# Weight units and modulation tiles stored in DRAM as two halves of 4 KB rows

**Profile.** The page is one execution under the profiler, slowest core; times in us unless marked ns, Lnnn a source line. Parts: engine busy times, 40 slices in busy tenths (PEclk is TensorE's granted clock), DMA queues, the critical chain, the costliest instruction groups (busy, mean ns, idle before and its releaser), DMA issues.

```text
span 1382.4 us, 16308 instructions; the slowest of 8 cores (1367.5 to 1382.4 us)
## 1 busy us (share of the span) xinstructions
PE 1271.0 (92%) x6679; PEld 960.2 (69%) x6679; DVE 910.6 (66%) x1036; ACT 524.7 (38%) x766; POOL 198.2 (14%) x176
## 2 busy tenths in 40 slices
PE   8999999999999999899999999899999997676665
PEld 7788788877888888788887788777877753221211
DVE  4576789878887877679978888835353213643333
ACT  5443544435545433454443544532433221110101
POOL 0000144400003000032520000300000001332220
PEclk9999999999999999999999999999999998555555
DMA  9999967996699699985999399859889899999996
GB/s 273 333 335 318 338 215 254 333 304 219 214 334 333 193 338 329 328 302 187 326 305 327 108 329 341 294 194 353 293 291 329 275 333 331 330 332 336 333 340 252
DMA packets 61369, 408.94 MB, mean 296 GB/s; under 512 B 6480, under 2 KB 10704, under 8 KB 13168
## 3 DMA queue, kind: packets, MB, share of 16 engines
q1 hardware_dynamic: 50816, 332.92, 72.3%
q0 software_dynamic: 10480, 75.00, 16.1%
HBM read 407.37 MB, written 0.26 MB: 295 GB/s over the span
## 4 chain that ended last, share of the span: by engine, by line
PE 45%; DMA 31%; DVE 17%; ACT 3%; issue 2%; POOL 1%; SPq 0%; POOLq 0%; ACTq 0%; DVEq 0%
PE ps L667 19%; DMA ring<-in_stream 11%; DMA BIG<-in_u_rows,BIG 11%; DVE wl L1925 6%; PE ps L934 5%; DMA BIG<-in_ada 4%; PE ps L922 3%; PE ps L904 3%; DMA aring<-in_ada 3%; DVE aring L1943 3%; PE ps L938 2%; PE ps L702 2%; DMA aring<-in_stream 2%; ACT wh L1294 2%; PE ps L875 1%
## 5 line engine op out<-in xcount | busy, mean ns | idle before, releaser
L1925 DVE TENSOR_TENSOR wl<-ring,wh 128x2048 fp32r<-128x2048 f32 (+1 forms) x132 | 302.2, 2290 | 112.7 <-ACT wh L1294 111.5
L1294 ACT ACTIVATE wh<-ring 128x2048 fp32r<-128x2048 f32 (+2 forms) x149 | 263.9, 1776 | 234.1 <-PE ps L667 102.1
L667 PE MATMUL ps<-wh,hhl 128*128 128x512 f32 (+1 forms) x1344 | 313.5, 385 | 10.3 <-ACT wh L1294 4.6
L667 PEld LDWEIGHTS ps<-wh,hhl 128*128 128x128 f32 x1344 | 246.9, 189 | 60.2 <-issue 8.0
L702 PE MATMUL ps<-hhl,wh 128*128 128x512 f32 x768 | 183.5, 391 | 5.3 <-ACT wh L1294 5.2
L702 PEld LDWEIGHTS ps<-hhl,wh 128*128 128x128 f32 x768 | 141.1, 188 | 33.4 <-issue 6.1
L667 PE MATMUL ps<-wl,hhl 128*128 128x512 f32 (+1 forms) x672 | 161.4, 382 | 0.0
L1294 ACT ACTIVATE BIG<-ps 128x256 f32<-128x256 f32 (+3 forms) x136 | 72.7, 541 | 231.7 <-PE ps L938 77.4
L1294 ACT ACTIVATE BIG<-BIG 128x256 f32<-128x256 f32 (+7 forms) x139 | 60.3, 434 | 256.2 <-DVE BIG L2581 159.2
L1943 DVE SCALAR_TENSOR_TENSOR aring<-aring,BIG 128x2048 f32<-128x2048 f32 x64 | 146.4, 2289 | 13.8 <-DMA aring<-in_ada 13.8
L1764 POOL TENSOR_TENSOR BIG<-BIG 128x256 f32<-128x256 f32 x48 | 86.1, 1795 | 416.7 <-DVE BIG L1935 416.7
(11 more groups left out here) (288 smaller groups left out, 1257.7 us busy)
## 6 DMA issues: line engine op xcount, KB each, us to landing
ring<-in_stream SPq DMA_DIRECT2D x156, 1024.0 KB, 13.5
aring<-in_ada SPq DMA_DIRECT2D x64, 1024.0 KB, 12.7
BIG<-in_ada SPq DMA_DIRECT2D x32, 1024.0 KB, 12.4
BIG<-in_stream SPq DMA_DIRECT2D x28, 1024.0 KB, 12.3
aring<-in_stream SPq DMA_DIRECT2D x18, 1024.0 KB, 10.0
X<-in_stream SPq DMA_DIRECT2D x7, 1024.0 KB, 7.9
ring<-in_stream SPq DMA_DIRECT2D x8, 640.0 KB, 14.6
ring<-in_stream SPq DMA_DIRECT2D x8, 512.0 KB, 14.8
```

The costliest lines, as they stand in the source:

```text
L667: last = mm(ps[:, 2 * pair + t, 0:cols], lhs[:, k, tok], rhs[:, s % 2, w], start=s == 0 and kk == 0 and j == 0, stop=s == R - 1 and kk == ...
L1294: return nc.scalar.activation(o, i, func, **kw)
L1925: return tt(blocks(wl[:, c % 2, :], cols), blocks(ring[:, c, :], cols), blocks(wh[:, c % 2, :].bitcast(F32), cols), ALU.subtract)
```

**Timings so far.**

| what | value |
|---|---|
| time, median of 3 runs | 1369.2 us (1367.93 to 1371.4) |
| span of the profiled execution, slowest core | 1382.4 us (cores 1367.5 to 1382.4) |
| TensorE / VectorE / ScalarE / GpSimd busy | 92% / 66% / 38% / 14% |
| TensorE weight loads busy | 69% |
| moved by DMA | 408.94 MB, mean 296 GB/s |
| SyncE's queue (hardware) | 332.92 MB, 72.3% of the 16 DMA engines' span |
| GpSimd's queue (software) | 75.00 MB, 16.1% |
| chain that ended last | TensorE 45%, DMA 31%, VectorE 17% |

**Reference program.**

```python
# x: 256 tokens x 2048, float32
for l in range(2):                      # two mixer layers, each about 6144 + 2048 columns of weights
    h = _rms_norm(x, g_pre); proj = h @ w_in[l]
    y = concat(o_a, o_b, o_c) @ w_out[l]         # three kinds of attention
    x = x + _rms_norm(y, g_post)
# one more block, modulated by a condition vector
mod = silu(c) @ w_ada + b_ada           # w_ada: 2048 x 12288, 96 MB
shift1, scale1, gate1, shift2, scale2, gate2 = split(mod)
h = rmsnorm(x, g) * (1 + scale1) + shift1
x = x + gate1 * (mixer(h @ w_in_2) @ w_out_2)
h2 = rmsnorm(x, g) * (1 + scale2) + shift2
x = x + gate2 * peer_ffn(h2, w_q, sub_keys, w_u[experts], w_v[experts])   # 128 experts of each token
return rmsnorm(x, g_final)
```

**Modification.** The host stores each 1 MB unit and each modulation tile as two halves: first columns 0 to 1023 of all 128 rows, then columns 1024 to 2047. The load writes the same SBUF bytes as before, now with 256 pieces of 4 KB in place of 128 pieces of 8 KB. Three kinds of load stay in size and pieces: the very first unit, already two loads of half the columns; units of which only the first 1024 columns are used; and the last group of token-major weights of each layer, of which 320 of 512 columns in each block are used and which keep the old layout in DRAM.

```diff
+            def in_halves(slot):
+
+                return slot.rearrange("p (h c) -> p h c", h=2)
+
...
                 if s:
-                    sp.dma_start(ring[:, s, :], stream[s]).then_inc(w_ready[s], 16)
+                    sp.dma_start(in_halves(ring[:, s, :]), stream[s].rearrange("h p c -> p h c")).then_inc(w_ready[s], 16)
                 else:
-                    sp.dma_start(ring[:, 0, 0:UNIT // 2], stream[0][:, 0:UNIT // 2]).then_inc(w_first, 16)
-                    sp.dma_start(ring[:, 0, UNIT // 2:], stream[0][:, UNIT // 2:]).then_inc(w_ready[0], 16)
+                    sp.dma_start(ring[:, 0, 0:UNIT // 2], stream[0, 0]).then_inc(w_first, 16)
+                    sp.dma_start(ring[:, 0, UNIT // 2:], stream[0, 1]).then_inc(w_ready[0], 16)
...
-                    sp.dma_start(ada_slot[k % ADA_SLOTS], ada[k]).then_inc(a_ready[k % ADA_SLOTS], 16)
+                    sp.dma_start(in_halves(ada_slot[k % ADA_SLOTS]), ada[k].rearrange("h p c -> p h c")).then_inc(a_ready[k % ADA_SLOTS], 16)
...
-            def used(slot, u):
-
+            def load(u):
+
+                slot_left(u)
+                slot, src = slots[slot_of(u)], stream[u]
                 at = u % (LAYER_G * R)
                 if u < G_MIX * R and (TM_G - 1) * R <= at < TM_G * R:
-                    return blocks(slot, TM_END)
-                if u < G_MIX * R and LAT_AT < at < LAT_AT + R:
-                    return slot[:, 0:LAT_U]
-                return slot
-
-            def load(u):
-
-                slot_left(u)
-                sp.dma_start(used(slots[slot_of(u)], u), used(stream[u], u)).then_inc(slot_ready[slot_of(u)], 16)
+                    whole = src.rearrange("h p c -> (h p c)").rearrange("(p c) -> p c", p=P)
+                    to, of = blocks(slot, TM_END), blocks(whole, TM_END)
+                elif u < G_MIX * R and LAT_AT < at < LAT_AT + R:
+                    to, of = slot[:, 0:LAT_U], src[0]
+                else:
+                    to, of = in_halves(slot), src.rearrange("h p c -> p h c")
+                sp.dma_start(to, of).then_inc(slot_ready[slot_of(u)], 16)
...
+def halves(units):
+
+    return np.ascontiguousarray(units.reshape(-1, P, 2, UNIT // 2).swapaxes(1, 2))
+
+
+def stream_layout(units):
+
+    out = halves(units)
+    for l in range(LAYERS):
+        last = slice((l * LAYER_G + TM_G - 1) * R, (l * LAYER_G + TM_G) * R)
+        out[last] = units[last].reshape(R, 2, P, UNIT // 2)
+    return out
```

More of the change, by code:

```diff
@@ L2670, in weight_stream @@
     assert s.shape[0] == GROUPS * R, (s.shape, GROUPS * R)
-    return s
+    return stream_layout(s)
 def fill(spec, width, values):
@@ L2717, in host @@
     return {
-        "stream": weight_stream(a), "ada": np.ascontiguousarray(ada), "cond": np.ascontiguousarray(rep(a["c_2"])), "small": small,
+        "stream": weight_stream(a), "ada": halves(ada), "cond": np.ascontiguousarray(rep(a["c_2"])), "small": small,
         "const1": None, "const2": None,
```

**Estimate beforehand.** The prediction took transfers in the first stages of the two layers as the bound; 3% more rate on 276 us of loads saves some 8 us, with no loss elsewhere, giving 1361 us, range 1345 to 1384 us.

**Effect.** The edit cost 0.6% of the run time.

| | time | runs |
|---|---|---|
| before | 1370.89 us median | 21 |
| with the change | 1379.22 us median | 21 |

The ratio is 1.006, with a 95% interval of 1.0034 to 1.0087: slower, by about 8 us. The profiled execution after took 1392.38 us, its slowest core 1389.4 us.

What follows compares the result with a forecast made beforehand.

Steps and rivals of the forecast that it cites:

- the kernel waits on these loads in the first stages of the two layers: First stages of both layers, not all later ones: transfers bind; from 50 to 100 us SyncE's queue fills 99.6% of DMA time.
- The 276 us on the chain: Chain that ended last: unit and modulation tile transfers hold 20%, some 276 of 1382 us.
- The number of packets: Loads the change touches: same bytes moved, data packets double from 128 of 8 KB for each MB.
- the rate is what memory gives: Saturated loads: memory shared with neighbour cores limits the rate, 334 to 336 GB/s against the gathers' 338, hiding packet cost.
- shorter pieces let reads overlap better: Unit and tile loads, 276 us: 3% more rate, some 8 us less; chance of faster 0.47.
- The strongest way to the other side: Same loads: 20 ns unhidden for each extra packet, 276 us grow by 14 us to 1383 us; chance of slower 0.28.
- the gathers stay as they are: Expert gathers, 11% of the chain: they keep their 8 KB pieces and 338 GB/s.

**Why the prediction was wrong.**

(Times of a core below are means over single cores at equal granted clock; the metric itself is the slowest of eight. A unit is a 1 MB load of weights, a tile a 1 MB load of the modulation matrix; the change has 209 units and 96 tiles in halves.) The main cause of the loss is a cost of each DMA packet that shows wherever SyncE's queue keeps the DMA engines full. Packets of 8, 4 and 2 KB took 309, 159 and 84 ns in the median, in every profile, which is 9 ns for the packet and 75 ns for each 2 KB. Loads of 1 MB in 128 pieces of 8 KB went at 335.3 GB/s, in 256 pieces of 4 KB at 327.5, and in 512 of 2 KB at 316.0, on one chip and with the engines busy all the time: 8 to 9 ns of an engine for each added packet.

- **That the kernel waits on these loads in the first stages of the two layers: right, but for fewer cores than it took.** Between 60 and 100 us the DMA share is 1.00 before and after. But TensorE was busy for 39.1 of the 40 us too; the prediction counted its matmuls and did not use that. Before the change the chain lay on loads in these 40 us on only 2 of the 8 cores; with the change it was 2 in one profile, at 332 GB/s, and 7 in the one at 327.5. The 276 us on the chain were those of the slowest core; the eight cores of that execution had 116 to 275 us, 194 in the mean, 25 of them at the end of the third block.
- **The number of packets: right.** It was said to double; SyncE's queue went from 50,816 to 89,856 packets, 128 more for each of 305 loads.
- **That the rate is what memory gives, so that the cost of more packets is hidden: this step failed.** It rested on the expert gathers, issued by another kind of queue, which run at the same 338 GB/s as the loads' 334 to 336. But the gathers are pieces of 8 KB too, so the likeness could not tell a limit of memory from a cost by the packet. Packets were indeed held up, by 81 ns in the mean for 8 KB beyond the 309; but in smaller pieces they were held up as long for the same bytes (81 and 77 ns), and the 9 ns for each packet came on top. Pieces of 4 KB took the rate from 335.3 to 327.5 GB/s, 2.3% less, or 2.4% more time for the same bytes. The Trainium skill, page "DMA: Bandwidth & Descriptors", section "Why small descriptors are slow (HBM only)", states two such costs, a fixed overhead for each packet of about 3 cycles inside the engine and 32 bytes of descriptor for each operation. The traces agree that there is a cost by the packet, 9 ns in all, and do not tell the two apart. The Trainium skill, page "HBM Reference", section "Specifications (TRN2)", puts a core's share at about 358 GB/s; with 8 KB pieces the traces came to 335 to 336 in the mean of the cores, below it, and the measurement decides.
- **That shorter pieces let reads overlap better, 3% more rate and 8 us less: wrong in sign.** Nothing in the profile before bore it. With the measured 2.4% more time for each byte, the same sum, 276 us of loads on the chain, gives 6.6 us more, and with the 194 us of the mean core 4.7. Measured were 5.7 us a core (about +-1.3) on a chip where change and kernel before ran side by side, and about 8 us in the medians of the slowest core. That the sum comes near is in part luck: it takes the time that loads have on the chain as fixed, and on the chip of the side-by-side runs that grew from 212 us in the mean core, with 8 KB pieces up to 860 us, to 233 with the change.
- **The strongest way to the other side was what happened.** It was a cost for each packet that is not hidden, at 20 ns and 1383 us. The mechanism was right; the size was off by two, since 9 ns were measured and the time was 1379 us.
- **That the gathers stay as they are: right** as far as shown; they have 11% of the chain before and after.

The rival that the 512 KB between the halves of a row were to blame is out. With the halves 8 KB apart and as many packets, a core took 1373.2 us against 1364.7 before on the same chip, and the rate at 60 to 100 us was 328 to 332 GB/s on its eight cores, where 8 KB pieces gave 334 to 339 in the profile before. That one part of the change is harmless is also out: the units alone cost 2.9 us and the tiles alone 4.2.

Halves in the third block alone, 88 of the 305 loads, cost 2.2 us. Its last 17 loads keep the DMA engines full once more; there the rate was 328 GB/s in place of 334 and the last load landed 2 us later, in one execution of each kernel.

Open is how the loss divides between units and tiles. The tiles alone cost no less than the units alone, with less than half of the packets; the intervals, 1 to 2 us each, allow a cost that goes by packets, and do not show it in so small a part. The mean rates on that chip do fall in the order of the packets, 337.3 GB/s with the tiles alone in halves, 335.3 with the units alone and 330.0 with both and 8 KB apart, but the kernel before was not profiled there. In the first comparison the two single profiles give a fall of only 1.2% (336.2 to 332.3 GB/s), half of that on the chip of the side-by-side runs, and it would explain 3 of the 8 us; whether those two profiles are of one chip is not on record. Open is also how much of a loss is SyncE's own: its issuing instructions took 127 us in all before, 169 us with the change and 414 us in quarters.

**What to carry to other kernels.**

Where a queue keeps the DMA engines full, keep the pieces as long as they come: the bytes were the same, and going from 8 to 4 KB cost 2.3% of the rate, going to 2 KB 5.8%. An equal rate of two kinds of transfer says what limits them only if their pieces differ in size. The trace times each packet: medians at two sizes give the fixed part and the part by the byte, without comparing two kernel times. The price of a lower rate can grow faster than the rate falls: 4 KB cost 5.7 us a core and 2 KB 32.8 us, for three times the added packets. In part this is because stretches where the loads had just kept up begin to wait for them: with 2 KB a stretch from 369 to 555 us, paced by TensorE before, grew from 187 to 192 us.

**What the runs showed of the hardware that was not expected.**

- A granted clock between the two levels of 2.4 and 1.2 GHz. In the profile after, cores 4 and 5, a pair, go to 0.81 at 574 us, together, and stay there for 159 us; with the tiles alone in halves cores 4 and 5 do so twice, at 290 and 739 us, for 160 us each. TensorE had been at 1.00 before and busy for 22 of the 25 us just ahead. In core 5 after:

```profile
550.00:575.00 25.00, 21.95 (x137) 20.62 (x136) 16.56 (x14) 9.65 (x9) 0.00 (x0) 0.99 1.01 325
...
690.00:733.00 43.00, 43.00 (x221) 38.31 (x221) 31.13 (x35) 16.05 (x30) 15.35 (x8) 0.81 0.82 261
740.00:790.00 50.00, 49.46 (x236) 36.57 (x235) 42.71 (x57) 25.12 (x60) 0.00 (x0) 1.00 0.61 205
```

- A stretch of this kind costs a pair about 20 us: cores 4 and 5 of the profile after took 1385 and 1389 us, the other six 1362 to 1374. By their mean clocks, the kernel before has it too, in 14 of its 17 executions on the first chip, so it is no effect of the change.
- The two cores of a pair end apart. In each execution one of them is the slower: it took 1379.1 us and the faster 1373.8 in the mean in the kernel before, 1385.5 and 1378.7 with the change, 1415.7 and 1402.7 in quarters of 2 KB, all on the second chip. Why the gap widens is not shown; the metric takes the slowest core.
- Two chips differ by 12 us a core in the same kernel, 1364.7 and 1376.4 us, at equal granted clocks.
